# Second mixer from raw rows, and a compression that walks its weights piece by piece

## What was changed

The compression takes one weight piece after the other, both column halves of a piece in turn, into four PSUM banks instead of two, and each piece's slot is given back by itself. At the joint behind the ffn TensorE turns the raw rows of X instead of rows scaled by ScalarE; sums of squares and their powers come last, and the scale goes into the copies of the projections into Z. In the second mixer the squares get two buffers, the rotation is cut into a scaling and a turning part and stands in another order among the pool copies, the copies of v stand before the splits of q and k, and these go by head (q and k of head 0 first); the attention waits for its own head's only.

```diff
-                    e.wait_ge(s("p_blk"), 2 if c - 3 < 8 else 4)
+                    e.wait_ge(s("p_blk"), c - 3 - 5)
...
             for n in range(2):
                 e.wait_ge(s("v_win"), AT["v_blk"] + 4 * n + 4)
-                e.wait_ge(s("a_win"), AT["a_q"] + 1 + n)
-                for m in range(2):
-                    for k in range(16):
-                        c = 6 + 2 * n + k // 8
...
-                        x = e.matmul(PS[n][:, m * 64:m * 64 + 62].rearrange("p (g c) -> p g c", g=2),
...
+                for c in (6 + 2 * n, 7 + 2 * n):
+                    e.wait_ge(s(f"w_ld{CH[c].slot}"), CH[c].loaded)
+                    for m in range(2):
...
+                        for k in range(8):
+                            k0 = 8 * (c % 2) + k
+                            x = e.matmul(PS[2 * n + m][:, 0:62].rearrange("p (g c) -> p g c", g=2),
...
                     x.then_inc(s("p_blk"), 1)
...
+            else:                                  # act_joint, p == 1
+                out(2)
+                high(0)
+                out(3)
+                for i in range(1, 4):
+                    high(i)
+                for i in range(4):
+                    sums(i)
...
+            else:                                  # dve_joint, p == 1
+                add(1)
+                out(2)
+                low(0)
+                add(2)
+                out(3)
+                low(1)
+                add(3)
+                low(2)
+                low(3)
+                for i in range(4):
+                    mean(i)
...
         def pe_joint_T(e, p, stage, i, XR):
-            e.wait_ge(s("a_xr"), 4 * p + i + 1)
+            if p == 0:
+                e.wait_ge(s("a_xr"), i + 1)
+            else:
+                e.wait_ge(s("v_x"), 8 + 2 * i + 2)
...
         def act_mix2(e):
+            e.wait_ge(s("a_ss"), 12)
...
-                    e.activation(Z[:, i, grp * 512:(grp + 1) * 512], PS[(H0, H1)[grp][i]][:, :], ACT.Copy).then_inc(s("a_z"), 1)
+                    e.wait_ge(s("g_r4"), jpow(1, "X", i))
+                    e.activation(Z[:, i, grp * 512:(grp + 1) * 512], PS[(H0, H1)[grp][i]][:, :], ACT.Copy, scale=RX4[:, i:i + 1]).then_inc(s("a_z"), 1)
...
-                if i:
-                    e.wait_ge(s("v_sq"), i)
-                e.activation(JK, Z[:, i, 0:1024], ACT.Square).then_inc(s("a_sq"), 1)
+                if i >= 2:
+                    e.wait_ge(s("v_sq"), i - 1)
+                e.activation(JK[i % 2], Z[:, i, 0:1024], ACT.Square).then_inc(s("a_sq"), 1)
...
+            for i in range(4):
+                v_out(57, i)
             act_split(e, 55)
-            for i in range(4):
-                e.wait_ge(s("p_pr"), CH[57].first_out + i + 1)
-                e.activation(Z[:, i, 1536:2048], PS[H0[i]][:, :], ACT.Copy).then_inc(s("a_z"), 1)
             act_pool_mix(e, 0)
             act_pool_mix(e, 1)
             act_split(e, 56)
+            v_out(59, 0)
             act_pool_mix(e, 2)
+            v_out(59, 1)
             act_pool_mix(e, 3)
-            for j in range(8):
-                act_put(e, XT["qk"] + j, j, PS[qk_bank(j)][:, :])
-            for i in range(4):
-                e.wait_ge(s("p_pr"), CH[59].first_out + i + 1)
-                e.activation(Z[:, i, 1024:1536], PS[H1[i]][:, :], ACT.Copy).then_inc(s("a_z"), 1)
+            v_out(59, 2)
+            put(0)
+
+            v_out(59, 3)
+            for n in range(1, 8):
+                put(n)
             act_split(e, 57)
...
+            dve_rope_scale(e, 0)
+            dve_rope_turn(e, 0)
+            dve_rope_scale(e, 1)
+            dve_rope_turn(e, 1)
+            dve_pool_band(e, 0)
             dve_split(e, 55)
-            dve_rope(e, 0)
-            dve_rope(e, 1)
-            dve_pool_band(e, 0)
...
+        QK_ORDER = (0, 4, 1, 5, 2, 6, 3, 7)
...
         def diff_logits(e, pair, ps):
             i, h = pair[0][0:2]
+            if i == 0:
+                e.wait_ge(s("v_xt"), XT["qk"] + (4 if h == 0 else 2 * h + 2))
...
         def pe_diff(e):
-            e.wait_ge(s("v_xt"), XT["qk"] + 8)
             e.wait_ge(s("a_z"), 12)
```

More of the change, by code:

```diff
@@ L297, in full @@
             return [(banks[i], PS[banks[i]][:, :], i, 0, 512) for i in range(4)]
-        JORD = (("P", 0), ("P", 1), ("X", 0), ("P", 2), ("X", 1), ("P", 3), ("X", 2), ("X", 3))
+        JORD = ((("P", 0), ("P", 1), ("X", 0), ("P", 2), ("X", 1), ("P", 3), ("X", 2), ("X", 3)),
+                (("P", 0), ("P", 1), ("P", 2), ("P", 3), ("X", 0), ("X", 1), ("X", 2), ("X", 3)))
         POW = {"mix": 1, "gln": 5, "j0": 6, "j1": 14, "sub": 22, "moe": 26, "emb": 30, "gate": 31}
@@ L351, in jpow @@
         def jpow(p, kind, i):
-            return POW[("j0", "j1")[p]] + JORD.index((kind, i))
+            return POW[("j0", "j1")[p]] + JORD[p].index((kind, i))
         def pool_joint(e, p):
-            for kind, i in JORD:
+            for kind, i in JORD[p]:
                 m, r = ((M4, R4), (MX4, RX4))[kind == "X"]
@@ L389, in act_joint @@
             out(1)
[L390 to L403, removed]
+            if p == 0:
+                sums(0)
+                out(2)
+                rows(0)
+                sums(1)
+                out(3)
+                high(0)
+                rows(1)
+                sums(2)
+                high(1)
+                rows(2)
+                sums(3)
+                high(2)
+                rows(3)
+                high(3)
+            else:
+                out(2)
+                high(0)
+                out(3)
[3 more added lines that the diff above has]
+                    sums(i)
         def dve_out_gain(e, p, c, half, i, GROW):
@@ L437, in dve_joint @@
             out(1)
[L438 to L450, removed]
+            if p == 0:
+                mean(0)
+                add(1)
+                out(2)
+                mean(1)
+                add(2)
+                out(3)
+                low(0)
+                mean(2)
+                add(3)
+                low(1)
+                mean(3)
+                low(2)
+                low(3)
+            else:
+                add(1)
+                out(2)
+                low(0)
+                add(2)
+                out(3)
+                low(1)
+                add(3)
+                low(2)
+                low(3)
+                for i in range(4):
+                    mean(i)
         def pe_joint_T(e, p, stage, i, XR):
-            e.wait_ge(s("a_xr"), 4 * p + i + 1)
+            if p == 0:
+                e.wait_ge(s("a_xr"), i + 1)
+            else:
+                e.wait_ge(s("v_x"), 8 + 2 * i + 2)
             if p == 0 and i == 2:
@@ L685, in pe_win @@
                 e.wait_ge(s("v_win"), AT["v_blk"] + 4 * n + 4)
-                e.wait_ge(s("a_win"), AT["a_q"] + 1 + n)
-                for m in range(2):
-                    for k in range(16):
-                        c = 6 + 2 * n + k // 8
-                        if m == 0 and k % 8 == 0:
-                            e.wait_ge(s(f"w_ld{CH[c].slot}"), CH[c].loaded)
-                        x = e.matmul(PS[n][:, m * 64:m * 64 + 62].rearrange("p (g c) -> p g c", g=2),
-                                     RING[:, CH[c].slot, (k % 8) * 256 + m * 128:(k % 8) * 256 + (m + 1) * 128],
-                                     BLK[n][:, k, :, 0:31], start=(k == 0), stop=(k == 15))
+                for c in (6 + 2 * n, 7 + 2 * n):
+                    e.wait_ge(s(f"w_ld{CH[c].slot}"), CH[c].loaded)
+                    for m in range(2):
+                        if c % 2 == 0:
+                            e.wait_ge(*((s("a_win"), AT["a_q"] + 1 + 2 * n + m), (s("a_win"), AT["a_kw"] + 1))[n * m])
+                        for k in range(8):
+                            k0 = 8 * (c % 2) + k
+                            x = e.matmul(PS[2 * n + m][:, 0:62].rearrange("p (g c) -> p g c", g=2),
+                                         RING[:, CH[c].slot, k * 256 + m * 128:k * 256 + (m + 1) * 128],
+                                         BLK[n][:, k0, :, 0:31], start=(k0 == 0), stop=(k0 == 15))
                     x.then_inc(s("p_blk"), 1)
@@ L753, in act_win @@
                 e.wait_ge(s("p_blk"), 2 * n + 2)
-                e.activation(HID[n][:, :, :, 0:31], PS[n][:, 0:128].rearrange("p (m x) -> p m x", m=2)[:, :, 0:62].rearrange(
-                    "p m (g c) -> p m g c", g=2), ACT.Gelu_apprx_tanh).then_inc(s("a_win"), 1)
+                for m in range(2):
+                    x = e.activation(HID[n][:, m, :, 0:31], PS[2 * n + m][:, 0:62].rearrange("p (g c) -> p g c", g=2), ACT.Gelu_apprx_tanh)
+                x.then_inc(s("a_win"), 1)
                 if n == 0:
@@ L870, in pe_cmp_keys @@
             e.wait_ge(s("d_cw2"), 48)
-            e.wait_ge(s("a_win"), AT["a_q"] + 3)
+            e.wait_ge(s("a_win"), AT["a_hid"] + 2)
             for m in range(2):
@@ L874, in pe_cmp_keys @@
             x.then_inc(s("p_gm"), 1)
-            e.wait_ge(s("a_win"), AT["a_kw"] + 1)
```

(84 more changed lines are left out.)

## What the kernel has to compute

```python
def compress_tokens(t, pos_emb, w1, w2):                # keys and values of the first mixer
    ...
    blocks = (blocks + pos_emb).reshape(B, G, n_cmp, CMP_BLOCK * dh)     # 31 blocks of 2048
    return jax.nn.gelu(blocks @ w1) @ w2                # w1 is 2048 x 256

h = h + rms_norm(ffn, norm_ffn_post[l])                 # the joint behind the ffn
...
hn = rms_norm_2(h, attn_norm[i])                        # second mixer
z = hn @ w_in[i]                                        # 1024 -> q 512, k 512, v 512, u 512
a_out = diff_attention(q, k, v, ...)                    # norm of q and k by head, rotation, softmax
p_out = pool_mixer(u, w_pool[i], pool_scale[i])
h = h + jnp.concatenate([a_out, p_out], axis=-1) @ w_out[i]
```

## Where the time went without the edit

| what | value |
|---|---|
| median of three runs | 2197.72 us |
| profiled execution | 2196.24 us, span 2194.4 us, mean granted TensorE clock 0.979 |
| TensorE busy | 2112.7 us (96%) |
| VectorE busy | 1532.9 us (70%) |
| ScalarE busy | 1382.3 us (63%) |
| chain that ended last | TensorE 87%, VectorE 6%, ScalarE 3%, issue 2%, DMA 1% |

### Profiler output for the unedited kernel

The page is one execution under the profiler, slowest core; times in us unless marked ns, Lnnn a source line. Parts: engine busy times, 40 slices in busy tenths (PEclk is TensorE's granted clock), DMA queues, the critical chain, the costliest instruction groups (busy, mean ns, idle before and its releaser), DMA issues.

```text
span 2194.4 us, 31904 instructions
## 1 busy us (share of the span) xinstructions
PE 2112.7 (96%) x10614; PEld 1741.3 (79%) x10614; DVE 1532.9 (70%) x1844; ACT 1382.3 (63%) x1840; POOL 260.9 (12%) x263
## 2 busy tenths in 40 slices
PE   7998898999999898879999999999999999999999
PEld 7886778888888787768888888888888888888877
DVE  4245744333332685778898888888898989898974
ACT  3145644322232534548888888888888888888873
POOL 0000001000000100012121211121212122121210
PEclk9988999999999999979999999999999999999999
DMA  5240202322233321259999999999999999999971
GB/s 184 57 149 2 76 30 79 104 96 96 77 115 118 102 77 45 97 204 358 361 366 365 369 363 365 361 365 365 371 362 362 371 363 363 364 363 356 376 278 44
DMA packets 86560, 511.27 MB, mean 233 GB/s; under 512 B 17285, under 2 KB 18905, under 8 KB 28890
## 3 DMA queue, kind: packets, MB, share of 16 engines
q1 hardware_dynamic: 71312, 487.61, 59.5%
q0 software_dynamic: 9536, 16.81, 3.1%
q10 hardware_dynamic: 5642, 5.91, 1.0%
HBM read 503.44 MB, written 23.07 MB: 240 GB/s over the span
## 4 chain that ended last, share of the span: by engine, by line
PE 87%; DVE 6%; ACT 3%; issue 2%; DMA 1%; POOL 0%; ACTq 0%; SPq 0%; POOLq 0%; DVEq 0%
PE PS L2459 16%; PE PS L2461 16%; PE PS L2460 16%; PE PS L255 9%; PE PS L257 9%; PE PS L256 9%; PE PS L2456 2%; PE PS L2355 1%; PE PS L2469 1%; PE PS L1100 1%; PE PS L1780 1%; DVE WL L250 1%; PE PS L692 1%; PE PS L1029 1%; DVE AR L1071 1%
## 5 line engine op out<-in xcount | busy, mean ns | idle before, releaser
L2349 DVE TENSOR_TENSOR WL<-RING,WH 128x2048 fp32r<-128x2048 f32 x385 | 873.0, 2288 | 96.3 <-ACT WH L2329 93.2
L2329 ACT ACTIVATE WH<-RING 128x1024 fp32r<-128x1024 f32 x770 | 806.2, 1059 | 182.0 <-PE PS L2461 176.4
L2459 PE MATMUL PS<-WH,RA 128*128 128x512 f32 x1540 | 640.2, 416 | 0.0
L2461 PE MATMUL PS<-WH,RA 128*128 128x512 f32 x1540 | 601.7, 391 | 0.0
L2460 PE MATMUL PS<-WL,RA 128*128 128x512 f32 x1540 | 601.1, 390 | 0.0
L2461 PEld LDWEIGHTS PS<-WH,RA 128*128 128x128 f32 x1540 | 289.9, 188 | 63.1
L2460 PEld LDWEIGHTS PS<-WL,RA 128*128 128x128 f32 x1540 | 290.6, 189 | 59.0
L2459 PEld LDWEIGHTS PS<-WH,RA 128*128 128x128 f32 x1540 | 291.7, 189 | 54.6
L255 PE MATMUL PS<-WH,RA 128*128 128x512 f32 (+2 forms) x592 | 229.7, 388 | 3.6 <-POOLq L2650 3.6
L256 PE MATMUL PS<-WL,RA 128*128 128x512 f32 (+2 forms) x592 | 226.4, 382 | 0.0
L257 PE MATMUL PS<-WH,RA 128*128 128x512 f32 (+2 forms) x592 | 226.2, 382 | 0.0
(11 more groups left out here) (380 smaller groups left out, 2379.9 us busy)
## 6 DMA issues: line engine op xcount, KB each, us to landing
RING<-w_experts SPq DMA_DIRECT2D x390, 1024.0 KB, 7.2
RING<-w_front SPq DMA_DIRECT2D x60, 1024.0 KB, 5.0
X<-x SPq DMA_DIRECT2D x4, 512.0 KB, 5.7
acc_scr<-X SPq DMA_DIRECT2D x4, 512.0 KB, 5.0
xs_scr<-AR SPq DMA_DIRECT2D x4, 512.0 KB, 3.3
X<-acc_scr SPq DMA_DIRECT2D x4, 512.0 KB, 4.8
out<-X SPq DMA_DIRECT2D x8, 256.0 KB, 2.0
AR<-AR ACTq DMA_DIRECT2D x12, 128.0 KB, 2.4
```

Of the source, the lines that this page charges most:

```text
L2329: e.activation(WH[:, m % 3, v], RING[:, m % 6, v], ACT.Copy).then_inc(s("m_hi"), 1)
L2349: e.tensor_tensor(WL[:, m % 3, :], RING[:, m % 6, :], WH[:, m % 3, :].bitcast(F32), ALU.subtract).then_inc(s("m_lo"), 1)
L2459: e.matmul(PS[bank][:, :], lhs[0][:, kr + k, :], WH[:, m % 3, c], start=False, stop=False)
L2461: x = e.matmul(PS[bank][:, :], lhs[1][:, kr + k, :], WH[:, m % 3, c], start=False, stop=(stop and k == 3))
```

## Measured

Change in run time: -0.6%.

The changed kernel took 2184.45 us (median of 4, 2183.77 to 2185.23) against 2197.35 us for the kernel before: 12.9 us less, a ratio of 0.994 (95% interval 0.9923 to 0.9957). The profiled execution took 2184.64 us, its span was 2182.8 us and the mean granted clock 0.981.

What follows compares the result with a forecast made beforehand. The prediction took TensorE, busy 96% of the span, to bound the kernel. Compression 7.5, joint 6 and attention's start 1.5 us sum to 15 us saved, giving 2183 us, range 2175 to 2191.

Steps and rivals of the forecast that it cites:

- the joint 6 us by itself: At the joint behind the ffn: 6 of the 6.5 us of TensorE's idle time and lower clock would come back.
- the vector work behind it to keep just ahead: Behind the joint: the following vector work was expected to stay just ahead of TensorE; no separate size given.
- squares in two buffers and reordered rotations: In the second mixer: squares in two buffers and rotations lie beside a busy TensorE and give nothing themselves.
- The slower way: Second mixer: later sums delay weight splits, TensorE waits, its clock falls; all gains lost plus 5 us, 2203 us; slower 0.03.
- Compression: 7.5 us forecast: Compression in the front: some 6 us from the earlier last piece and projection, 1 to 2 from lower clock, together 7.5.
- loading the last weight piece earlier: Compression: last piece ends at about 114.5 instead of 123, projection starts at about 116.7; some 6 us saved.
- the clock term: Compression: 1 to 2 us more saved from time TensorE spent at lower clock.
- The attention's start: 1.5 us forecast: Behind the second mixer's projections: three value copies move ahead, attention starts with half of q and k; about 1.5 us.
- Passing on to the end: From the front onward: gains count in full only where TensorE stands still or runs at its lower clock.

## Looking back

### Why the prediction was close, and which of its steps failed

The forecast was 2183 us (range 2175 to 2191) and the kernel took 2184.45, 12.9 us less than before. The total came out near, but three of the steps under it did not, and one of them is the main cause.

**Main cause: the new joint and the new order of the second mixer, together.** The prediction gave the joint 6 us by itself, expected the vector work behind it to keep just ahead, and said that squares in two buffers and reordered rotations lie beside a busy TensorE and give nothing. The last of these steps failed: it is the new order that let the other two come true. With the joint alone put into the kernel before, the time was 2199.12 us against 2198.24, a ratio of 1.0005 (0.9996 to 1.0014). With joint and order but the old compression it was 2191.2 us against 2198.14, a ratio of 0.9973 (0.996 to 0.9986). With the order of the second mixer put back in the changed kernel the time rose to 2194.63 us, some 9 us by the ratios.

VectorE's first sum of the squares and its copy of the first pool band, in the kernel before and then in the changed one:

```profile
784.28 1.22 DVE L1676 TENSOR_REDUCE AR<-AR 128x16 f32<-128x1024 f32 x1 [1.19 <-ACT AR L1568]
806.12 0.68 DVE L1515 COPY AR<-PS 128x512 f32<-128x512 f32 x1
778.10 4.70 DVE L1729 TENSOR_REDUCE AR<-AR 128x16 f32<-128x1024 f32 x4 [1.19 <-ACT AR L1605]
792.10 0.69 DVE L1545 COPY AR<-PS 128x512 f32<-128x512 f32 x1 [0.22 <-PE PS L1532]
```

TensorE's wait for that copy in the kernel before:

```profile
PE PS L1509 <- DVE AR L1515: 0.7, 1, 0.7
```

The wait of 0.7 us looked like slack and was a tie: VectorE arrived last, so that an earlier TensorE only waits longer unless VectorE comes earlier too. From the first sum to the copy VectorE took 21.8 us; in the changed kernel it takes 14.0 and now waits itself. The four sums take 4.7 instead of 8.3 us, and a weight split that stood ahead of the rotations, with a wait of 2.0 us, comes behind the copy. With the joint alone TensorE was 6.8 us early, VectorE's sums only 1.9 (782.37), and its 21.8 us stayed: TensorE waited 4.4 us for the copy, ran at a granted clock of 0.55 from 805 to 810 us, and the experts' first gather came at 955.73 us against 955.70. I read "TensorE is busy" as "VectorE does not matter".

In the changed kernel the joint does give 6.2 us (its last transposes are 11.3 us earlier, 5.1 of which come from the compression), and they stay; with 0.9 us up to the first pool mix these are 7.1 of the 12.4 us that the trace can place. The order was not run by itself. With the old joint put back in the changed kernel (2191.6 us) the first gather came 6.3 us earlier than in the kernel before, 5.2 of them from the compression, so that by this one trace the order without the joint is worth about 1 us. Whether the squares or the moved split alone would have been enough was not tried.

**The slower way.** The prediction's way to a slower kernel, with a chance of 3%, was that TensorE waits for weight splits of the second mixer: 2203 us. TensorE does wait for vector work with the joint alone, but for the pool copy, and that costs the joint's gain and no more. In the changed kernel the reordering takes the wait away: between 725 and 820 us TensorE waits for nobody.

**Compression: 7.5 us forecast, 5.1 measured at the key product.** The forecast was 6 us from loading the last weight piece earlier and 1 to 2 us of lower clock on top. The first held: the projection behind the compression was to start at 116.7 and started at 117.11. What failed is the clock term. (Of the 5.1 us, 0.3 were there when the compression began, in these two traces.) TensorE's wait was not removed but moved, from 3.3 us ahead of the fourth weight piece to 2.8 us ahead of the next projection, whose weights are split only at 117.07. The clock falls there as it did before. With matmuls that nobody reads put into that wait of the changed kernel, the projection started at 117.27 and the key product came 2.0 us earlier, at 120.62. Most of what the new order wins is clock too: with its wait filled in the same manner the kernel before ran the 48 records behind it in 5.57 instead of 10.43 us, with the weights 0.3 us earlier, and was 4.3 us faster. The waits only show as time lost to the clock if one counts what runs behind them: the trace of the kernel before had the 5 us in plain sight, as 48 records that took 10.43 us where 64 of the same kind took 7.15.

**The attention's start: 1.5 us forecast, 0.2 measured.** The term stood for value copies moved from ahead of the first softmax, and for an attention that waits for its own head only. The first softmax does come 1.5 us earlier against the stages ahead of it, as forecast: the second logits move by 13.9 us where the last transposes of q and k ahead of them moved by 12.4. But attention now starts with less delay, TensorE uses up its filler, the matmuls of another product that the kernel puts between the attention's steps, at full clock by 824.3 us and then waits 3.7 us for that softmax; the clock falls, and the six matmuls behind it take 2.85 us instead of 1.59. The third logits are back at 12.4 us. Before, the idle time lay ahead of the filler, where half clock cost nothing, as TensorE still waited 1.0 us for the softmax behind it. With matmuls that nobody reads in the new wait, the stretch from second to third logits was 4.1 instead of 5.7 us.

**Passing on to the end.** That an earlier start arrives at the end held: the shift is 12.4 us at the third logits and 12.7 at the first gather. With the compression alone put back, the key product came 4.7 us later, the first gather 4.3, and the span was 4.1 us longer; the experts' loads, busy for 0.98 of the time from 1000 to 2000 us, swallowed next to nothing of it.

The sum as it was: 5.1 for the compression, 6.2 for the joint, 0.9 more up to the first pool mix, 0.2 net at the attention, together 12.4 of the 12.9 us. The forecast of 15 had 2.4 too much for the compression and 1.3 for the attention's start, and 1.1 too little for joint and mixer. That the total was near is in part luck: the misses offset each other, and the joint's 6 us stayed only through an order that was priced at nothing. What stays open is the last half microsecond: the span shows 11.6 us and the medians 12.9.

On the clock, the Trainium skill (TensorE: Matmul & The Clock Gate, Part 1) gives two levels and says that "the default state is throttled, and activity releases the throttle". The traces here show the two levels, with 0.43 or 0.23 us from one matmul of 512 columns to the next, and the falls told above come behind waits. The release differs: the 48 compression records kept TensorE busy for 10.43 us in the kernel before and the granted clock stayed at 0.50, so that being busy did not by itself release it. The Trainium skill (ScalarE activation tables: per-element evaluation and per-set limits, What a function is on this engine) puts one table load of 1283 ns between functions of different sets. The trace agrees with a load of 1.28 us ahead of the first softmax in both kernels; in the changed kernel it lies inside the wait of 3.7 us.

### What to carry to other kernels

Before an early start is booked as gain, follow the second-longest chain to the next place where the two engines meet: here a wait of 0.7 us was a tie, and a change that gives nothing alone and one that gives about 1 us without it can give 7 us together. Undo the parts one at a time and also try one alone, since undoing each of three parts here cost 7, 6 and 9 us by the ratios, 22 in all, and the whole change is worth only 12.9. And where a wait can't be removed, ask what stands behind it: here matmuls that nobody reads, put into a wait, were worth 1.5 to 4 us.

### What the runs showed of the hardware

I had not expected how long the clock stays low. Behind the 3.3 us wait of the kernel before TensorE was busy throughout, first with the 48 compression records and then with the projection, and the windows show 0.50 from 115 to 125 us and 0.86 from 125 to 130. In the changed kernel the projection stands right behind the 2.8 us wait, with windows of 0.51, 0.80 and then 1.00 from 125 us on. Nor does the length of a wait alone tell whether the clock falls: two of 0.8 and 1.1 us at the joint of the changed kernel left it at 1.00, while with the compression's wait filled in the kernel before, a wait of 1.17 us ahead of the projection was followed by matmuls at half clock, 0.63 us a record instead of 0.39.
